# A one-core layer kernel with a mixture of experts: head rebuilt, first item peeled, experts loaded in fixed order

## The diff under test

- The first four tiles of w_ada are loaded by rows (256 rows, 2048 columns each) into the gate/up slots, and multiplied in four column groups of 32 into one bank. The result is transposed, and shift and scale are applied by columns to a token matrix that has been transposed (and multiplied by 1/rms in the same product) before.
- The slots of the other head tiles are given explicitly. The modulation tiles 4 to 11 are all summed on VectorE over their row blocks, with one product with ones behind.
- The output product goes token half by token half. The second norm, the transposes, the logits and the routing are done for each half.
- h goes into the accumulators ahead of the loop, g2 is applied to each item's rows and to b_dn, and the final norm reads the accumulators. Items' rows are added as one float32 part where they were two float32r parts.
- Item 0 (expert 0) is peeled off the loop. The table jobs and the b_dn products lie inside it, and the gate/up biases are transposed for all 32 experts ahead and read by expert number.
- SyncE loads every expert once, in fixed order, waiting for the items before that expert; all items of an expert use the same loaded tiles.

```diff
+HEAD_TILES = ([("adak", j, j, "adaP") for j in range(4)] + [("in", Q0, 4, "qk3"), ("in", V0, 5, "v3")]
+              + [("ada", NT * a, a - 4, f"ada{a}") for a in range(4, 8)]
+              + [("in", R0, 0, "r1"), ("in", C0, 1, "c1"), ("ada", NT * 8, 4, "ada8"), ("in", X0, 2, "x1"),
+                 ("in", B0, 3, "b1"), ("ada", NT * 9, 5, "ada9"), ("ada", NT * 10, 4, "ada10"),
+                 ("ada", NT * 11, 5, "ada11"), ("out", 0, 4, "wo01"), ("out", NT, 5, "wo11")])
...
-            for t, (what, col) in enumerate(HEAD_TILES):
-                j, n = head_slot(t), head_nth(t)
-                if n:
-                    after_job(sp, LAST_JOB[t - SLOTS])
-                sp.dma_start(ring[:, j], source[what].rearrange("(k p) n -> p k n", p=P)[:, :, col:col + NT])\
-                    .then_inc(landed[j], 16)
-                if t in (2, 3):
-                    half, src = t - 2, (x, ctx_tok)[t - 2]
-                    sp.dma_start(x_mix[half * 64:half * 64 + 64], src[0].rearrange("(m p) n -> p m n", p=64))\
-                        .then_inc(l_x, 16)
+            for t in range(2):
+                sp.dma_start(h1[:, t, :], x[0, t * P:(t + 1) * P, :]).then_inc(l_x, 16)
+            for t in range(2):
+                sp.dma_start(ctx_rows[:, t, :], ctx_tok[0, t * P:(t + 1) * P, :]).then_inc(l_ctx, 16)
+            for t, (what, col, j, job) in enumerate(HEAD_TILES):
+                if head_nth(t):
+                    after_job(sp, last_job_before(t, j))
+                if what == "adak":
+                    sp.dma_start(ring_gu[:, j], w_ada[0].rearrange("(t c p) n -> p t c n", p=P, c=GU_K)
+                                 [:, col, :, 0:4 * NT]).then_inc(landed[j], 16)
+                else:
+                    sp.dma_start(ring[:, j], source[what].rearrange("(k p) n -> p k n", p=P)[:, :, col:col + NT])\
+                        .then_inc(landed[j], 16)
 
             for j in range(SLOTS):
-                after_job(sp, LAST_JOB[NHEAD - SLOTS + j])
+                after_job(sp, last_job_before(len(HEAD_TILES), j))
                 load_expert_tile(j, 0)
             sp.wait_ge(tab_ready, 1)
-            n_items = sp.value_load(table[0:1, ICOLS:ICOLS + 1], min_val=1, max_val=ITEMS)
-            with sp.Fori(0, GROUPS) as g:
-                with sp.If(g * GROUP + 1 < n_items):
-                    with sp.Fori(0, GROUP) as r:
-                        i = sp.snap(g * GROUP + r + 1)
-                        with sp.If(i < n_items):
-                            e = sp.value_load(table[0:1, bass.ds(i, 1)], min_val=0, max_val=E - 1)
-                            for j in range(SLOTS):
-                                if j == GU - 1:
-                                    sp.wait_ge(gu_full, i * 4)
-                                elif j == SLOTS - 1:
-                                    sp.wait_ge(dn_full, i * 2 + 2)
-                                else:
-                                    sp.wait_ge(used[j], i * 2)
-                                load_expert_tile(j, e)
-
-            last_gu, last_dn = sp.snap(n_items * 4), sp.snap(n_items * 2 + 2)
-            sp.wait_ge(gu_full, last_gu)
-            sp.wait_ge(dn_full, last_dn)
-            sp.dma_start(fin_n[:, :], final_norm_w.partition_broadcast(P)).then_inc(l_fin, 16)
-            for t in range(2):
-                sp.wait_ge(f_step, 10 + 2 * t)
-                sp.dma_start(out[0, t * P:(t + 1) * P, :], fin_y[:, t, :]).then_inc(stored, 16)
-            sp.wait_ge(stored, 32)
+            with sp.Fori(1, E) as e:
+                first = sp.value_load(table[0:1, bass.ds(e + ICOLS + 1, 1)], min_val=1, max_val=ITEMS)
+                first2, first4 = sp.snap(first * 2), sp.snap(first * 4)
+                for j in range(SLOTS):
+                    if j == GU - 1:
+                        sp.wait_ge(gu_full, first4)
+                    elif j == SLOTS - 1:
+                        sp.wait_ge(dn_full, first2)
+                    else:
+                        sp.wait_ge(used[j], first2)
+                    load_expert_tile(j, e)
+
+            for t in range(2):
+                for h in range(2):
+                    sp.wait_ge(f_step, 2 * t + h + 1)
+                    sp.dma_start(out[0, t * P:(t + 1) * P, h * NT:(h + 1) * NT], fin_y[:, t, h * NT:(h + 1) * NT])\
+                        .then_inc(stored, 16)
+            sp.wait_ge(stored, 64)
...
+            ps = await_job(act, "adaP")
+            act.wait_ge(ada_rest, 3)
+            was_read(copy(ada_sb[:, :], ps[:, :]), "adaP")
+            for g in (2, 3):
+                for half in range(2):
+                    after_read(act, f"xT{g}{half}")
+            act.wait_ge(mod_ready, 1)
+            for k in range(KC):
+                act.activation(hnT[:, 1, k, :], hnT[:, 1, k, :], ACT.Identity, bias=shift_c[:, k, 1:2],
+                               scale=scale_c[:, k, 1:2]).then_inc(hn_c, 1)
...
+            ps = await_job(dve, "modT")
+            dve.wait_ge(c_ready, 2)
+            after_read(dve, "cT")
+            turned_mod = ps[:, :].rearrange("p (q n u) -> p n q u", q=4, n=4)
+            for n in range(2):
+                dve.tensor_tensor(shift_c[:, 4 * n:4 * n + 4, :], turned_mod[:, n, :, 0:2],
+                                  cols0[:, 16 + 4 * n:20 + 4 * n].unsqueeze(2).broadcast_to([P, 4, 2]), ALU.add)\
+                    .then_inc(mod_step, 1)
+            for n in range(2):
+                ins = dve.scalar_tensor_tensor(out=scale_c[:, 4 * n:4 * n + 4, :], in0=turned_mod[:, 2 + n, :, 0:2],
+                                               scalar=1.0,
+                                               in1=cols0[:, 24 + 4 * n:28 + 4 * n].unsqueeze(2).broadcast_to([P, 4, 2]),
+                                               op0=ALU.add, op1=ALU.add)
+                if n:
+                    was_read(ins, "modT")
+                else:
+                    ins.then_inc(mod_step, 1)
+            dve.wait_ge(mod_step, 3)
+            after_read(dve, "modT")
+            dve.tensor_tensor(scale_c[:, :, :], scale_c[:, :, :],
+                              cols0[:, 64:72].unsqueeze(2).broadcast_to([P, KC, 2]), ALU.mult).then_inc(mod_ready, 1)
+            dve.wait_ge(mod_ready, 1)
+            for g in (0, 1):
+                for half in range(2):
+                    after_read(dve, f"xT{g}{half}")
+            for k in range(KC):
+                dve.tensor_scalar(hnT[:, 0, k, :], hnT[:, 0, k, :], scale_c[:, k, 0:1], shift_c[:, k, 0:1],
+                                  ALU.mult, ALU.add).then_inc(hn_x, 1)
...
+            joined(0, 0)
+            joined(0, 1)
+            half_squares(0)
+            normed(0)
+            joined(1, 0)
+            rest(0)
+            dve.wait_ge(l_bdn, 16)
+            dve.wait_ge(g2_ready, 1)
+            after_read(dve, "ada10")
+            after_read(dve, "ada11")
+            dve.wait_ge(l_router, 32)
+            dve.wait_ge(pool_step, at_step["tables"])
+            route(0)
+            half_squares(1)
+            joined(1, 1)
+            normed(1)
+            rest(1)
...
+            def token_rows(i, i2):
+                dve.wait_ge(dn_full, i2)
+                dve.wait_ge(slot_w_ready, i)
+                dve.scalar_tensor_tensor(out=y_tok[:, :], in0=dn_ps[:, :], scalar=slot_w[:, 0:1], in1=g2h[:, :],
+                                         op0=ALU.mult, op1=ALU.mult).then_inc(y_s, 1)
...
+                dve.wait_ge(f_sq, 2 * t + 2)
+                dve.tensor_scalar(bias_f[:, t:t + 1], sums_f[:, 2 * t:2 * t + 1], 1.0 / D, EPS, ALU.mult, ALU.add)\
+                    .then_inc(f_bias, 1)
+                dve.wait_ge(f_root, t + 1)
+                dve.reciprocal(rstd_f[:, t:t + 1], rstd_f[:, t:t + 1]).then_inc(f_inv, 1)
+                dve.wait_ge(f_inv, t + 1)
                 for h in range(2):
                     cols = slice(h * NT, (h + 1) * NT)
...
-            for a in range(4):
-                ada(a, lambda k: c_mix[:, k].rearrange("p a b -> p (a b)"))
-            ada(4, lambda k: c_all[:, k, :])
-            for m in range(4):
-                pe.wait_ge(hn_ready, m + 1)
+            for g in range(4):
+                pe.wait_ge(diag_done, g + 1)
                 for half in range(2):
-                    ps = await_bank(pe, f"hnT{m}{half}")
+                    ps = await_bank(pe, f"xT{g}{half}")
                     for k in range(4):
-                        ins = pe.transpose(ps[:, k * P:(k + 1) * P], x_mix[:, m, (4 * half + k) * P:(4 * half + k + 1) * P],
-                                           ident[:, :])
-                    filled(ins, f"hnT{m}{half}")
-            after_read(pe, "hnT30")
-            after_read(pe, "hnT31")
+                        cols = slice((4 * half + k) * P, (4 * half + k + 1) * P)
+                        ins = pe.matmul(ps[:, k * P:(k + 1) * P], (h1, ctx_rows)[g // 2][:, g % 2, cols], diag[:, g, :],
+                                        start=True, stop=True)
```

(211 more changed lines are left out.)

996 lines of the change are left out of this document (473 added, 523 removed).

## The program it belongs to

```python
mod = silu(c) @ w_ada + b_ada;  mod_ctx = silu(c_ctx) @ w_ada + b_ada      # w_ada 1024 x 6144
sh1, sc1, g1, sh2, sc2, g2 = split(mod, 6)                                  # the context uses sh1, sc1 of mod_ctx
hn = rms_norm(x, norm1_w) * (1 + sc1) + sh1
q, k, v, r, a_f, a_b, B, C, X = split(hn @ w_in)                            # k, v, a_f, a_b for the context too
y_gla = rms_norm(gla_forward + gla_backward, gla_norm_w) * silu(r)          # 4 heads, chunks of 64
y_conv = B * depthwise_conv3(C * X)
h = x + g1 * (concat(y_gla, y_conv) @ w_out)                                # w_out 1024 x 1024
t = rms_norm(h, norm2_w) * (1 + sc2) + sh2
e, w = top4(t @ router_w + router_b), softmax over the 4
gu = t @ w_gu[e] + b_gu[e]                                                  # 1024 x 2048 per expert
act = (clip(up, -7, 7) + 1) * min(gate, 7) * sigmoid(1.702 * min(gate, 7))
h = h + g2 * sum(w * (act @ w_dn[e] + b_dn[e]))                             # 1024 x 1024 per expert
out = rms_norm(h, final_norm_w)
```

## The kernel as it stood

| what | value |
|---|---|
| median of three runs | 1266.88 us (1266.6 to 1268.63) |
| profiled execution, its own time | 1268.37 us |
| its span, granted TensorE clock | 1266.9 us, 0.978 |
| PE, DVE, ACT, POOL busy | 1129.2, 307.3, 178.2, 25.5 us |
| bytes moved, mean rate | 467.36 MB, 369 GB/s |
| share of the chain that ended last: DMA, PE | 56%, 37% |
| the same down products of the first two items start | 317.75, 344.72 us |
| rate in most slices of the loop | 427 to 430 GB/s |

### Its profile

One profiled execution on the slowest core, in us unless ns is written; L12 is line 12 of the kernel. 1 busy time (PEld: TensorE's weight loads), 2 busy tenths in 40 slices (PEclk: granted clock), 3 DMA queues, 4 the chain that ended last, 5 costly groups with the idle time before them and its releaser, 6 DMA issues.

```text
span 1266.9 us, 17215 instructions
## 1 busy us (share of the span) xinstructions
PE 1129.2 (89%) x6645; PEld 521.1 (41%) x6645; DVE 307.3 (24%) x723; ACT 178.2 (14%) x364; POOL 25.5 (2%) x66
## 2 busy tenths in 40 slices
PE   5899999979999998888888888888888888888884
PEld 2454777464444433433333333333333333333332
DVE  1445434251211121221111111111122111111114
ACT  0313110130111111111111111111111111111112
POOL 2201000100000000000000000000000000000000
PEclk9999999967999999999999999999999999999998
DMA  9985751634999999999999999999999999999994
GB/s 314 327 300 182 277 199 68 207 118 176 421 429 427 429 429 429 427 428 429 430 427 428 429 430 429 426 429 429 430 426 428 429 430 428 427 429 429 429 427 169
DMA packets 52191, 467.36 MB, mean 369 GB/s; under 512 B 4032, under 2 KB 4096, under 8 KB 26672
## 3 DMA queue, kind: packets, MB, share of 16 engines
q1 hardware_dynamic: 50320, 460.87, 87.8%
q0 software_dynamic: 1856, 6.28, 1.7%
HBM read 466.09 MB, written 1.05 MB: 369 GB/s over the span
## 4 chain that ended last, share of the span: by engine, by line
DMA 56%; PE 37%; DVE 2%; SPq 2%; issue 1%; ACT 1%; DVEq 0%
DMA ring_gu<-in_w_gu_dram 54%; PE bank L1450 15%; PE bank L1147 9%; PE bank L1476 3%; PE bank L1272 3%; DMA ring<-in_w_ada_dram 2%; SPq L431 1%; SPq L427 1%; PE bank L1411 1%; DVE gu_b L1087 1%; PE bank L1430 1%; PE bank L1188 1%; PE bank L1401 1%; PE bank L1306 0%; PE bank L1354 0%
## 5 line engine op out<-in xcount | busy, mean ns | idle before, releaser
L1450 PE MATMUL bank<-ring_gu,xs 128*64 128x512 f32 x2112 | 483.7, 601 | 52.7 <-DMA ring_gu<-in_w_gu_dram 49.8
L1450 PEld LDWEIGHTS bank<-ring_gu,xs 128*64 128x64 f32 x2112 | 143.0, 137 | 346.4 <-issue 237.6
L1476 PE MATMUL bank<-ring_dn,act_st 128*64 128x512 f32 x1056 | 233.9, 594 | 40.6 <-DVE act_st L1104 40.6
L1476 PEld LDWEIGHTS bank<-ring_dn,act_st 128*64 128x64 f32 x1056 | 87.3, 137 | 162.1 <-issue 162.1
L1057 DVE TENSOR_SCALAR pick<-slot_no,item_pos 128x128 bf16<-128x128 f32 x68 | 19.1, 281 | 412.1 <-PE bank L1497 412.1
L1067 DVE SCALAR_TENSOR_TENSOR y_lo<-bank,slot_w,y_hi 128x512 fp32r<-128x512 f32 x34 | 25.5, 750 | 238.7 <-ACT y_hi L668 237.8
L1087 DVE TENSOR_TENSOR gu_b<-bank,bias_items 128x512 f32<-128x512 f32 x66 | 45.4, 687 | 126.4 <-PE bank L1465 126.4
L564 ACT ACTIVATE put<-bank 128x256 fp32r<-128x256 f32 x33 | 12.7, 384 | 437.8 <-PE bank L1497 437.8
L1147 PE MATMUL bank<-ring,hnT 128*128 128x512 f32 (+1 forms) x160 | 64.4, 563 | 0.0
L668 ACT ACTIVATE y_hi<-bank,slot_w 128x512 fp32r<-128x512 f32 x34 | 23.4, 687 | 245.7 <-PE bank L1476 244.9
L1391 PE MATMUL bank<-pick,hn_parts 128*128 128x64 bf16 x1632 | 54.3, 194 | 0.0
(11 more groups left out here) (249 smaller groups left out, 654.1 us busy)
## 6 DMA issues: line engine op xcount, KB each, us to landing
ring_gu<-in_w_gu_dram SPq DMA_DIRECT2D x132, 2048.0 KB, 25.5
ring_dn<-in_w_dn_dram SPq DMA_DIRECT2D x66, 2048.0 KB, 22.6
ring<-in_w_ada_dram SPq DMA_DIRECT2D x12, 2048.0 KB, 20.3
ring<-in_w_in_dram SPq DMA_DIRECT2D x6, 2048.0 KB, 13.9
ring<-in_w_out_dram SPq DMA_DIRECT2D x2, 2048.0 KB, 7.9
ada_bias<-in_b_ada_dram POOLq DMA_DIRECT2D x8, 256.0 KB, 5.8
ada_bias<-in_b_ada_dram POOLq DMA_DIRECT2D x1, 1024.0 KB, 8.8
norm_bc<-in_norm_w_dram POOLq DMA_DIRECT2D x2, 512.0 KB, 9.8
```

The source lines that it names most:

```text
L1450: ins = pe.matmul(gu_ps[n][h * TOK:(h + 1) * TOK, :], xs[:, GU_K * j + c, :], cols.rearrange("p (a b) -> p a b", b=8)[:, :, 4 * h:4 * h + ...
L1476: ins = pe.matmul(dn_ps[h * TOK:(h + 1) * TOK, :], act_st[:, DN_K * n + c % 2 * 2 + c // 2, :], ring_dn[:, n, c, h * NT:(h + 1) * NT], sta ...
```

## On the chip

New time over old: 0.9731, so faster.

The kernel after takes 1232.37 us (1230.93 to 1236.04) against 1266.74 us; the ratio is 0.9731 (95% interval 0.9716 to 0.9746), 34.4 us less.

A forecast was written before the change was run, and what follows sets the result against it. The prediction took gate/up weight transfers to set the end, so a shorter head moves it. Its terms were 1266.9 - 50 (head) + 15 (table) - 17 (sharing) - 5 (tail) = 1210, with stalls 1212 us; range 1192 to 1238.

The forecast's parts named there:

- the head: Work before the first gate/up products: new front, sums on VectorE and moved products, less new waits, net -50 us.
- the wait for the table: First item holds the table work and base products, and the second expert's transfers wait for the table: +15 us.
- The transfers set the end: From the first expert on, gate/up transfers bound the kernel: 29.36 us an item against TensorE's 26.97 us.
- Sharing one expert's tiles is worth less than the tiles: 32 loads for 33 items save 29.4 us of transfers, which idle while both items use the ring: -17 us net.
- the distance from the logits to the first gate/up products: Between logits and first gate/up products: bias products and 7.2 us of base products move behind those products, -19 us.
- 9 us given back for new waits: In the head: new waits for late tiles and more products before the logits cost about 9 us.
- The new front: Start to the projections: modulation tiles as 8 KB rows in four column groups bring 68.66 to about 41, -28 us.
- Two modulation products turned into sums on VectorE: In the head: two full modulation products of 6.9 us each become sums on VectorE, -12 us.
- The end, -5 forecast: Tail: multiplications by g2 and the residual leave the 12 us behind the last product, -5 us.
- The way to a slower kernel: In each item, index read and longer accumulation lift TensorE to about 32 us, ending near 1290 us; chance of slower 0.05.

## Afterwards

### Why the prediction was right

The forecast was 1212 us with a range of 1192 to 1238; 1232.37 us lies inside, on its slow side: 55 us of gain were forecast and 34.4 measured. The direction and the mechanism of the loop were right. One term, the head, was far too large. That the time still lies in the range owes something to its width, and to the wait for the table, which cost 8 us less than forecast.

**What caused the measured 34 us.** Three things: loading the six tiles of an expert once for its two items, 16.5 us (with six tiles loaded for every item again the span was 1247.2 us, not 1230.7); moving the table and b_dn products behind the first gate/up products, 10 to 12 us (put back alone, 1242.5 us, of which 1.9 us arose ahead of them); the shorter end, 5.4 us by the two traces, which no run takes alone. They make 32 to 34 of the 36.2 us between the spans. All the rest of the rebuilt head together is worth some 2 to 4 us: with the table work put back, the second expert's transfers start at 299.83 us, before the change at 301.5.

**The transfers set the end: right.** Before the change they ran from 301.5 us to the last gate/up tile; after it they do so from 287.75 us but for one hole from 730 to 741 us. Where a run moved the first transfer for the second expert by +12.1, -14.7 or -3.9 us, the span moved by +11.8, -13.1 and -3.6 us. The rate in the steady slices was 427 to 430 GB/s in nearly all of them, in every kernel. The Trainium skill, "Perfetto Trace Analysis", section "Roofline", gives about 435 GB/s as the bound of one core's 16 DMA engines; the trace agrees, with 428 to 429 GB/s in the steady stretch.

**Sharing one expert's tiles is worth less than the tiles: right, -17 forecast.** The stretch of the transfers became 17.1 us shorter, and the kernel that loads the tiles again prices sharing at 15.3 us there and 16.5 us at the end. Six tiles are 29.4 us. But the ring holds one expert, so nothing can be loaded until the second item frees slot 0: the rate fell to 7 GB/s from 730 to 741 us, and 29.4 us less a hole of about 12 us with its restart is the 17 us. Behind the hole the transfers run at full rate again (427 GB/s from 743 to 1206 us).

**Table and b_dn work inside the first item: the sign right, the size off.** +15 us was forecast for the wait of the second expert's transfers for the table. In fact the first transfer waits only 7.1 us (gate/up of slot 0 done at 280.6, transfer at 287.75). In return the distance from the logits to the first gate/up products was to shrink by 19 us, and went from 28.4 to 7.5 us, 20.9 us less. The clock had a part in this work's price: the eight b_dn products took 7.19 us before and 3.63 us after.

```profile
287.71 7.19 PE bank L1430 x8
```

```profile
289.79 3.63 PE bank L1528 x8
```

The first line is from before, the second from after. The granted clock over these products was 0.50 before and 1.00 after, where gate/up products lie between the waits for the table. With the table work put back ahead of them it was 7.19 us at 0.50 again.

**The head, -50 forecast, -20.7 measured at the end of the first gate/up tile: the step that failed.** By stretches, from the two traces:

| stretch | before | after | difference |
|---|---|---|---|
| start to the first projections | 68.66 | 48.91 | -19.8 |
| from there to the output product | 154.09 | 179.18 | +25.1 |
| from there to the end of the last logits | 43.74 | 41.34 | -2.4 |
| from there to the first gate/up products | 28.41 | 7.53 | -20.9 |
| the gate/up products of slot 0 | 6.41 | 3.65 | -2.8 |

The forecast had summed parts as if none waited for another, with 9 us given back for new waits. In the second row TensorE is busy for about as long as before (150.2 us, 151.4 before) but idle for 29.0 us where it was 2.7:

- The new front was to save 28 us. The projections start at 48.9 instead of 68.66, so it saved 19.8 us. The four row tiles landed at 37.9 us, and transposing, scaling by columns and the low-rank product took 11 us more.
- Two modulation products turned into sums on VectorE were to save 12 us. They saved nothing. (A third, of tile 4, stood ahead of the projections before and belongs to the front.) Each sum keeps VectorE for 6 us, TensorE's queue meets it in order, and the tile of each is loaded only when an earlier sum has freed a slot. TensorE waited 17.1 us where it meets them, nearly all in two places, 4.8 us at 133 us and 11.5 us at 159 us:

```profile
PE bank L1241 <- DVE ring L832: 17.1, 4, 11.5
PE bank L1429 <- DVE o_rows L1006: 6.2, 2, 5.2
```

  (Waits of the kernel after from 30 to 232 us: total, times, longest.) The 4.8 us are a late tile: tile 9 lands at 125.96 us, and the sums of 9 and 10 follow one another up to 137.95. With both loaded ahead of a projection tile that is used later, that wait was gone and the head's last sum product started 8.3 us earlier, about 3 us of it by a clock that stayed at 1.00. Of the 11.5 us only 5.5 us are the sum: with seven eighths of it left out TensorE still waited 5.95 us there, as VectorE does other rows and modulation work ahead of that sum, which begins at 164.1 us, 5.4 us after TensorE has run out of work. With seven eighths of the sums of both last tiles left out the kernel took 1219.13 us, 13.1 us of span less. So these two sums, with the waits and the lower clock that came with them, took back two thirds of what the front had won. No run puts the two products back in place of the sums, so how the two ways compare is worked out from these traces and not measured.
- The second line is a further part of the error. One of the removed products had run while VectorE made the rows that TensorE needs next:

```profile
214.03 7.06 PE bank L1147 x16
```

  Without it TensorE waits there for 6.2 us in all, and VectorE's rows take 7.3 us (218.96 to 226.24) from the end of TensorE's products to the transposes that need them. That product had cost next to nothing.
- From the output product to the last logits it is 41.3 us where it was 43.7, though a product of 6.9 us left this stretch: the transposes of the gate/up biases, the first half's addition of h to the accumulators and the waits for the second half's norm, which now stand in it, used up most of it.

The output product thus starts 5.3 us later than before, though the projections start 19.8 us earlier. The Trainium skill, "VectorE: DVE Perf Modes", section "The TRN2 errata — SBUF-src ops pay a fixed extra latency per instruction", gives (N+151)/0.96 ns for an fp32 tensor_tensor, 691 ns for 512 elements. The 128x512 adds in the loop, which read one operand from a PSUM bank, took 688 ns here. The three-operand steps of the sums took 752 ns; seven of them with a first step of 0.5 us are the 6 us of a sum.

**The end, -5 forecast: right, -5.4.** The residual is in the accumulators already and g2 is in the rows. A small part was not in the forecast: before, VectorE started at 1255.39, when the last norm's weights had landed, 0.9 us after TensorE's last product; after, they are loaded earlier.

**The way to a slower kernel did not come.** TensorE's period rose by 0.8 us, from 26.97 to 27.76, and stayed below the 29.36 us of the transfers, so the index read and the dearer adding of rows cost nothing at the end.

### What to carry to other kernels

When weights stream at full rate, find the transfer from which they never pause again and ask of each part of a change how far it moves that transfer; in this kernel parts ahead of it that did not move it were worth nothing. A tile that is used twice is worth its transfer time less the hole that holding it leaves, here in a ring of one expert's size. Before taking a product off an engine, look whether another engine's wait lies beneath it: a product that fills a wait is free, and replacing it with a sum on an engine whose queue is in order can put that sum on the path, with all that stands ahead of it in that queue. In this kernel small dependent work was cheaper between large products than ahead of them: the same b_dn products took 3.63 us there and 7.19 us ahead, at a granted clock of 1.00 and of 0.50.

### What the runs showed beyond that

- One float32 part is dearer than two float32r parts. Adding an item's rows took 1.12 us for eight products in the two parts before, and 1.92 us after for four products, which the profile shows as eight records; that is the 0.8 us by which the item's period grew.
- A gain in the head can be lost to the clock. With the tiles of two sums loaded earlier and the last sum 8.3 us earlier, the gather and the first gate/up products took 9.0 us instead of 5.2 us, at a granted clock of 0.55 instead of 1.00 over this work. Why it was lower there is not settled, and what TensorE did before does not tell the two apart: the last logits and the products around them took the same time (259.6 to 264.4 us, busy all of it at 0.76; in the kernel after 267.5 to 272.4 us, busy all of it at 0.74), and so did the stretch before (busy 3.1 of 4.9 us at 1.00 in both).
- Single traces of the head differ by a microsecond or two in stretches whose code is the same: the first projections start between 46.75 and 49.07 us in the kernel after and the four kernels made from it, and the output product starts 1.9 us later in one of them before its edit is reached. A difference of that size between two of these traces is no sign of an effect.
